# A decoder layer on one core: earlier opening loads for stick-breaking, the experts' last blocks in another order, buffers in shared memory

## The chip, the core and the metric

The kernel runs on one core of a Trainium2 chip. TensorE multiplies matrices, VectorE and ScalarE work on tiles in SBUF and PSUM, GpSimd and SyncE mostly issue transfers. The metric is the device time of one execution in microseconds, lower is better.

## The reference, cut to what matters

One layer of a hybrid decoder, for a prompt of 1024 tokens and 8 sampled tokens, width 1024, all in 32-bit floats:

```python
u = rmsnorm(x, g_mix);  z = u @ w_in          # q, k, v of 12 dilated heads and of 8 stick-breaking heads, two gates
# stick-breaking, per head (q, k of 64 columns), keys before the query only:
z = q @ k.T * hd ** -0.5 + bias
log_1mb = where(causal, -softplus(z), 0)
a = where(causal, exp(-softplus(-z) + suffix_sum(log_1mb) - log_1mb), 0);  o = a @ v
# merge, then experts (top 2 of 32, in blocks of 128 rows):
h = x + (sigmoid(ga) * (oa @ w_oa) + sigmoid(gb) * (ob @ w_ob)) @ w_out
y = (silu(xi @ w_gate[e]) * (xi @ w_up[e])) @ w_down[e]
# finish:
h = h + wt0 * y0 + wt1 * y1
h = h + sigmoid(rmsnorm(h, g_ple) @ w_pg) * (p @ w_pp);  out = rmsnorm(h, g_final)
```

For the sampled tokens (decode) stick-breaking runs over two pages of 128 cached keys and values each, found through a page table.

## The kernel before, in words

The program is a row of stages, each a block with a barrier of all engines at its end: norm, projection, decode (with six chunks of gate columns beside it), stick-breaking (with the other ten chunks of gates), dilated attention, merge, routing, experts, finish. A stage's first instructions on an engine can't run ahead of the barrier. There is no scheduler: the order on each engine is the order in which the functions are written.

Every product of 32-bit operands is made of three: `products` (lines 90 to 92) multiplies high by low, low by high and high by high parts. So each operand is first cut: ScalarE copies it to the rounded high part, VectorE subtracts to get the low part.

**decode_and_gates.** SyncE loads the cached keys, for each of 8 requests and 2 pages, to e_pk (lines 1168 and 1169), and then the value pages to the memory of c_kq. VectorE multiplies the key pages by the queries (1304) and reduces to scores (1308, semaphore e_s_full). SyncE then waits only for the last gate rows to be stored.

**stick_and_gates.** It works on four pairs of heads. load(p) (lines 470 to 473) is four transfers, q, k, v and the bias of a pair, to one of two buffers; load_gate(c) (477) loads one chunk of gate weights, waiting until the chunk before it is cut (s_wl_full). SyncE issues load(0), load_gate(0), load(1), load_gate(1). ScalarE loads its function table (567), cuts chunk 0 and chunk 1 (572), and only then reads the first scores into s_z (598). VectorE makes the low parts (629). TensorE makes scores (512), then a share of the gate products of each step (548). From then on the engines go step by step: ScalarE reads scores, VectorE masks, folds, scans, TensorE turns and multiplies by v.

**experts.** Blocks of 128 rows run through a pipeline, each with gate, up and down product. The parts named here by block: `gate`, `up`, `turn_hidden` (transposes the hidden tile x_hm to x_tph), `down` on TensorE; `high` (cuts weights, 2139), `high_hidden` (2149), `high_down` (2145), `output` (2155) on ScalarE; `low` (2202), `gated` (2207), `hidden` (2213), `hidden_T` (2219), `low_down` (2224) on VectorE. A down product waits for hidden_T of its block and for the low parts of its down weights. After the loop each engine runs `end`, which drains the last blocks and cuts the two halves of w_pg for finish (the calls with last + 1). GpSimd scatters each block's rows to ys. The down weights wd have a tensor of their own.

**finish.** Nine tiles of tokens. SyncE loads gain, p (f_pt) and h (f_h) of the first two tiles, w_pp, the other h, the last gain (lines 2343 to 2354). GpSimd loads the two expert rows of each token, y (f_y, 2371); two tiles have room, and the third waits for VectorE. VectorE mixes h and y (`mixed`, 2474), norms, and in `turned` (2495 to 2501) makes TensorE's operand from the transposed tile; ScalarE cuts w_pp (2452), VectorE makes its low part (2506). Before turned(1) VectorE waits for the last gain (gf_in). TensorE transposes (2382, 2388), then multiplies p by w_pp and the normed tile by w_pg.

Cut expert weights and their buffers (x_wg, x_wu and their parts) are held from routing to the end of the program in a stack of tensors that are placed from the right side of memory. u2, the normed tokens, is freed after routing.

## Time and profile before

| what | us |
|---|---|
| median of three runs (2101.54, 2101.57, 2108.4) | 2101.57 |
| the profiled execution | 2106.87 |
| its span | 2105.2 |
| TensorE busy | 1813.0 (86%) |
| VectorE busy | 1211.1 (58%) |
| ScalarE busy | 961.6 (46%) |
| GpSimd busy | 194.6 (9%) |

The profile is of one execution; its times are counted from the span's start. The barrier before stick-breaking opens at 579.4, the one before finish at 1932.6; the loop of the experts runs from about 1320. A share of busy time is an average over stages that differ, so what a wait costs is read where it stands. The idle time in brackets behind an instruction is that of its engine just before it, with what ended it. The granted clock of TensorE is given as a share of 2.4 GHz.

### The profile page before, as it was taken

How to read it: one execution, taken by the hardware profiler on the slowest of the kernel's cores; microseconds unless marked ns; L12 is line 12 of the kernel's file. 1: busy time of each engine (PE TensorE's matmuls, PEld its weight loads, DVE VectorE, ACT ScalarE, POOL GpSimd, SP SyncE). 2: the span in 40 equal slices, each digit the busy share in tenths (PEclk: the TensorE clock that was granted, in tenths of full speed). 3: DMA queues.
4: the chain of work that ended last, by engine and by line, in shares of the span. 5: the costliest groups of instructions: out<-in, count | busy, mean ns of one | idle time of the engine just before them, and what ended most of it. 6: DMA issues, size and time to landing. Idle time of an engine off the chain costs nothing. (4 is left out here: it accounts for less than half of the span.)

```text
span 2105.2 us, 27974 instructions
## 1 busy us (share of the span) xinstructions
PE 1813.0 (86%) x10016; PEld 1543.4 (73%) x10016; DVE 1211.1 (58%) x1587; ACT 961.6 (46%) x1351; POOL 194.6 (9%) x297
## 2 busy tenths in 40 slices
PE   5999999978978888776687993799999999994898
PEld 4999999978966666644477873588888888883685
DVE  5122222215158999642265326799999999993664
ACT  4111111111146776422454112577777787773464
POOL 0011111120000000000022000221111111111000
PEclk8999999987788999887589995899999999997899
DMA  3344434377045210140054322799999999993420
GB/s 121 111 120 120 120 120 120 100 213 226 31 139 158 67 56 31 68 134 2 21 168 156 130 101 81 298 391 377 375 381 380 380 377 379 377 389 144 155 89 31
DMA packets 153294, 380.93 MB, mean 181 GB/s; under 512 B 21667, under 2 KB 94995, under 8 KB 132740
## 3 DMA queue, kind: packets, MB, share of 16 engines
q1 hardware_dynamic: 116594, 308.16, 40.5%
q0 software_dynamic: 16864, 41.24, 6.4%
q10 hardware_dynamic: 19762, 30.56, 4.1%
q8 instruction: 45, 0.74, 0.1%
q14 instruction: 29, 0.24, 0.0%
HBM read 326.86 MB, written 77.37 MB: 192 GB/s over the span
## 5 line engine op out<-in xcount | busy, mean ns | idle before, releaser
L90 PE MATMUL p_acc<-uh,p_wl 128*128 128x344 f32 x720 | 235.0, 326 | 13.6 <-DVE ul L296 9.2
L92 PE MATMUL p_acc<-uh,p_wh 128*128 128x344 f32 x720 | 230.7, 320 | 0.0
L91 PE MATMUL p_acc<-ul,p_wh 128*128 128x344 f32 x720 | 230.6, 320 | 0.0
L308 DVE COPY p_zk<-p_tp 128x512 f32<-128x512 f32 (+1 forms) x90 | 44.2, 547 | 305.6 <-PE p_tp L229 305.6
L272 ACT ACTIVATE p_zc<-p_acc 128x344 f32<-128x344 f32 x90 | 41.2, 458 | 322.8 <-PE p_acc L92 322.8
L2202 DVE TENSOR_TENSOR x_wgl<-x_wg,x_wgh 128x2048 fp32r<-128x2048 f32 x66 | 148.3, 2288 | 21.2 <-ACT x_wgh L2139 19.2
L2202 DVE TENSOR_TENSOR x_wul<-x_wu,x_wuh 128x2048 fp32r<-128x2048 f32 x66 | 148.3, 2288 | 17.3 <-ACT x_wuh L2139 17.3
L2224 DVE TENSOR_TENSOR x_wdl<-x_wd,x_wdh 128x1024 fp32r<-128x1024 f32 x128 | 148.2, 1220 | 8.4 <-ACT x_wdh L2145 8.4
L90 PEld LDWEIGHTS p_acc<-uh,p_wl 128*128 128x128 f32 x720 | 135.6, 188 | 18.4 <-issue 15.0
L92 PEld LDWEIGHTS p_acc<-uh,p_wh 128*128 128x128 f32 x720 | 135.9, 189 | 0.0
L91 PEld LDWEIGHTS p_acc<-ul,p_wh 128*128 128x128 f32 x720 | 135.8, 189 | 0.0
L2145 ACT ACTIVATE x_wdh<-x_wd 128x1024 fp32r<-128x1024 f32 x128 | 124.8, 1059 | 0.0
L2139 ACT ACTIVATE x_wuh<-x_wu 128x2048 fp32r<-128x2048 f32 x64 | 118.7, 1907 | 1.3 <-PE x_U L92 1.3
L2139 ACT ACTIVATE x_wgh<-x_wg 128x2048 fp32r<-128x2048 f32 x64 | 119.0, 1917 | 0.0
L90 PE MATMUL x_Y<-x_wdh,x_hl 128*128 128x512 f32 x256 | 103.5, 404 | 7.0 <-DVE x_hl L2219 7.0
L90 PE MATMUL x_G<-x_wgh,x_xl 128*128 128x512 f32 x256 | 102.3, 400 | 4.7 <-DVE x_xl L2196 4.7
L90 PE MATMUL x_U<-x_wuh,x_xl 128*128 128x512 f32 x256 | 103.4, 404 | 0.0
L92 PE MATMUL x_G<-x_wgh,x_xh 128*128 128x512 f32 x256 | 102.9, 402 | 0.0
L91 PE MATMUL x_U<-x_wul,x_xh 128*128 128x512 f32 x256 | 102.1, 399 | 0.0
L91 PE MATMUL x_G<-x_wgl,x_xh 128*128 128x512 f32 x256 | 102.1, 399 | 0.0
L91 PE MATMUL x_Y<-x_wdl,x_hh 128*128 128x512 f32 x256 | 101.0, 394 | 0.0
L92 PE MATMUL x_Y<-x_wdh,x_hh 128*128 128x512 f32 x256 | 100.8, 394 | 0.0
(357 smaller groups left out, 4346.1 us busy)
## 6 DMA issues: line engine op xcount, KB each, us to landing
x_wg<-in_w_gate SPq DMA_DIRECT2D x64, 1024.0 KB, 7.0
x_wu<-in_w_up SPq DMA_DIRECT2D x64, 1024.0 KB, 7.6
x_wd<-in_w_down SPq DMA_DIRECT2D x32, 2048.0 KB, 12.2
zT<-p_zc ACTq DMA_DIRECT2D x30, 516.0 KB, 3.5
p_w<-in_w_in SPq DMA_DIRECT2D x30, 512.0 KB, 5.5
ztok<-p_zk POOLq DMA_DIRECT2D x30, 512.0 KB, 4.6
m_gate<-gT SPq DMA_DIRECT2D x16, 516.0 KB, 4.1
f_y<-ys POOLq DMA_DIRECT2D x16, 512.0 KB, 4.9
```

What stands on the lines that cost most here:

```text
L90: pe.matmul(out, w_low, m_high, start=first, stop=False)
L91: pe.matmul(out, w_high, m_low, start=False, stop=False)
L92: return pe.matmul(out, w_high, m_high, start=False, stop=last)
L272: act.activation(zc[:, b, s * NS:(s + 1) * NS], acc[b * NSPLIT + s][:, 0:NS], ACT.Copy).then_inc(zc_full, 1)
L308: dve.tensor_copy(zk[0:r, b, t0:t0 + m, :], tp[j % 2][0:r, 0:m, :]).then_inc(zk_full, 1)
L2139: act.activation(wh[:, HALVES[half], :], w[:, HALVES[half], :], ACT.Copy).then_inc(full, 1)
L2145: act.activation(wdh[:, k, :], wd[:, b, k, :], ACT.Copy).then_inc(dh_full, 1)
L2202: dve.tensor_tensor(wl[:, s, :], w[:, s, :], wh[:, s, :], ALU.subtract).then_inc(full, 1)
L2224: dve.tensor_tensor(wdl[:, k, :], wd[:, b, k, :], wdh[:, k, :], ALU.subtract).then_inc(dl_full, 1)
```

## The change

1. The first loads of stick-breaking (pair 0 and gate chunk 0) are issued in decode by SyncE, after the value pages, behind a wait for all sixteen key-page scores. They go to the key pages' memory, which is now allocated around both stages; q, k and v of pair 1, the gate weights and one of the two s_r buffers lie there too. Stick-breaking begins with load(1).
2. In the experts' `end`, TensorE runs down(last - 1) before up(last); ScalarE cuts w_pg's second half after high_hidden(last); VectorE runs hidden(last) after low_down(last, 1).
3. wd (experts) and h (finish) are views of u2's memory, which stays allocated to the end; the held weight buffers are allocated from the left side.
4. In finish, SyncE waits for both transfers of the first y before p1, h1 and w_pp, and for those of the second y before the other h; GpSimd waits for the first y before it issues the second.

```diff
# stick_and_gates
-        q = sb("s_q", [P, 2, SEQ])
...
-        bias = sb("s_bias", [P, 2, 2])
+        q = (g["opening"]["q"], g["opening"]["q1"])
...
+        bias = (g["opening"]["bias"], sb("s_bias", [P, 2]))
-        r = sb("s_r", [P, 2, SEQ])
+        r = (g["opening"]["r0"], sb("s_r", [P, SEQ]))
-        gw = sb("s_g_w", [P, KD, P])
+        gw = g["opening"]["gw"]
...
-            load(0)
-            load_gate(0)
             load(1)
             load_gate(1)
# decode_and_gates
-        PK = sb("e_pk", [P, DEC, PG, B_W])
+        PK = g["opening"]["pages"][:, :].rearrange("p (b x n) -> p b x n", b=DEC, x=PG)
...
+            o = g["opening"]
+            sp.wait_ge(es_full, DEC * PG)
+            sp.dma_start(o["q"][:, :], g["zT"][3 * CA, :, 0:SEQ]).then_inc(o["qkv_in"][0], 16)
+            sp.dma_start(o["k"][:, :], g["zT"][3 * CA + CB, :, 0:SEQ]).then_inc(o["qkv_in"][0], 16)
+            sp.dma_start(o["bias"][:, :], g["b_sb"][:, 0:2].broadcast_to([P, 2])).then_inc(o["qkv_in"][0], 16)
+            sp.dma_start(o["gw"][:, :, :], win_v[:, :, QKV + chunks * P:QKV + (chunks + 1) * P]).then_inc(o["gw_in"], 16)
+            sp.dma_start(o["v"][:, :, :], ztok[0:SEQ, :].rearrange("(t p) n -> p t n", p=P)
+                         [:, :, 3 * A_W + 2 * B_W:3 * A_W + 2 * B_W + P]).then_inc(o["qkv_in"][0], 16)
             for j in range(2):
                 sp.wait_ge(g_out[j], 16 * ((chunks + 1 - j) // 2))
# experts, end() of TensorE, ScalarE, VectorE
-        wd = sb("wd", [P, 2, KF, D])
+        wd = g["u2"][:, :, :].rearrange("p t d -> p (t d)")[:, 0:2 * KF * D].rearrange("p (b k n) -> p b k n", b=2, k=KF)
...
                 turn_hidden(last - 1)
+                down(last - 1, 0, np_ - 1)
                 up(last)
-                down(last - 1, 0, np_ - 1)
                 turn_hidden(last)
...
                 high(last + 1, wg, wgh, wg_in, g_full, gh_full)
-                high(last + 1, wu, wuh, wu_in, u_full, uh_full)
                 output(last - 1, 0, np_ - 1)
                 high_down(last, 1, np_ - 1)
                 high_hidden(last)
+                high(last + 1, wu, wuh, wu_in, u_full, uh_full)
                 output(last, 1, np_ - 1)
...
                 hidden_T(last - 1)
-                hidden(last)
                 for half in range(2):
                     low(last + 1, half, wg, wgh, wgl, gh_full, gl_full)
                 low_down(last, 1)
+                hidden(last)
                 hidden_T(last)
# finish
-        h = sb("h", [P, TT, D])
+        h = g["u2"]
...
                 load_h(t)
+                if t == 0:
+                    sp.wait_ge(y_in[0], 32)
             sp.dma_start(wpp, kp("w_pp")).then_inc(wpp_in, 16)
+            sp.wait_ge(y_in[1], 32)
             for t in range(2, TT):
                 load_h(t)
...
             for t in range(TT):
+                if t == 1:
+                    pool.wait_ge(y_in[0], 32)
                 need(pool, mix, 2 * (t - 1))
# build
-            return weights.enter_context(nc.sbuf_tensor(n, s, d, side="right"))
+            return weights.enter_context(nc.sbuf_tensor(n, s, d))
```

**SyncE between decode and stick-breaking.** Before, the last value page, the wait for the gate rows and the barrier, then both pairs:

```order
L1169 DMA c_kq<-in_cache_sb 128x512
L1071 UNCONDITIONAL_BRANCH [waits g_g_out1,g_g_out0]
L465 UNCONDITIONAL_BRANCH [waits barrier_Pool_Activation_PE_DVE_SP_release]
L470 DMA s_q<-zT 128x1024
L471 DMA s_k<-zT 128x1024
L472 DMA s_v<-ztok 128x8x128
L473 DMA s_bias<-in_b_sb 128x2
L477 DMA s_g_w<-in_w_in 128x8x128
L470 DMA s_q<-zT 128x1024
L471 DMA s_k<-zT 128x1024
L472 DMA s_v<-ztok 128x8x128
L473 DMA s_bias<-in_b_sb 128x2
L477 DMA s_g_w<-in_w_in 128x8x128 [waits s_wl_full] x2
```

Now (e_pk stands for every buffer in the key pages' memory: in the order below q, k, the bias, gate weights and v of the opening, then q, k, v of pair 1 and the gate weights of chunks 1 and 2):

```order
L1167 DMA c_kq<-in_cache_sb 128x512
L1199 DMA e_pk<-zT 128x1024 [waits e_s_full]
L1200 DMA e_pk<-zT 128x1024
L1201 DMA s_bias<-in_b_sb 128x2
L1202 DMA e_pk<-in_w_in 128x8x128
L1203 DMA e_pk<-ztok 128x8x128
L1069 UNCONDITIONAL_BRANCH [waits g_g_out1,g_g_out0]
L465 UNCONDITIONAL_BRANCH [waits barrier_Pool_Activation_PE_DVE_SP_release]
L470 DMA e_pk<-zT 128x1024
L471 DMA e_pk<-zT 128x1024
L472 DMA e_pk<-ztok 128x8x128
L473 DMA s_bias<-in_b_sb 128x2
L477 DMA e_pk<-in_w_in 128x8x128 [waits s_wl_full] x2
```

Five transfers moved from behind the barrier to before it, with a wait for the scores ahead of them, and pair 1 is the first thing behind the barrier.

**ScalarE at the experts' end.** Before:

```order
L2132 ACTIVATE x_sg<-x_G 128x512
L2149 ACTIVATE x_hh<-x_tph 128x512
L2138 ISA
L2139 ACTIVATE x_wgh<-x_wg 128x2048 x2
L2139 ACTIVATE x_wuh<-x_wu 128x2048 x2
L2155 ACTIVATE x_y<-x_Y 128x512 x2
L2145 ACTIVATE x_wdh<-x_wd 128x1024 x4
L2149 ACTIVATE x_hh<-x_tph 128x512
L2155 ACTIVATE x_y<-x_Y 128x512 x2
```

Now (u stands for wd in u2's memory):

```order
L2138 ACTIVATE x_sg<-x_G 128x512
L2155 ACTIVATE x_hh<-x_tph 128x512
L2144 ISA
L2145 ACTIVATE x_wgh<-x_wg 128x2048 x2
L2161 ACTIVATE x_y<-x_Y 128x512 x2
L2151 ACTIVATE x_wdh<-u 128x1024 x4
L2155 ACTIVATE x_hh<-x_tph 128x512
L2145 ACTIVATE x_wuh<-x_wu 128x2048 x2
L2161 ACTIVATE x_y<-x_Y 128x512 x2
```

The output of the last block but one (x_y) and the cut of the last down weights (x_wdh) moved ahead of the cut of w_pg's second half (x_wuh), which now stands behind the last hidden tile. On TensorE the down product of the last block but one likewise moved ahead of the up product of the last, and on VectorE the last x_hm moved from ahead of the low parts of w_pg's first half to behind the last down weights' low parts (x_wdl).

**SyncE at the head of finish.** Before:

```order
L2344 DMA f_gp<-in_g_ple 128x8
L2349 DMA f_pt<-in_p_prompt 128x256
L2346 DMA f_h<-h_kept 128x1024
L2349 DMA f_pt<-in_p_prompt 128x256
L2346 DMA f_h<-h_kept 128x1024
L2351 DMA x_wu<-in_w_pp 128x2x1024
L2346 DMA f_h<-h_kept 128x1024 x6
L2346 DMA f_h<-h_kept 8x1024
L2354 DMA f_gf<-in_g_final 128x1024
```

Now (u stands for h):

```order
L2350 DMA f_gp<-in_g_ple 128x8
L2355 DMA f_pt<-in_p_prompt 128x256
L2352 DMA u<-h_kept 128x1024
L2355 DMA f_pt<-in_p_prompt 128x256 [waits pool_dma_y_in0]
L2352 DMA u<-h_kept 128x1024
L2359 DMA x_wu<-in_w_pp 128x2x1024
L2352 DMA u<-h_kept 128x1024 [waits pool_dma_y_in1]
L2352 DMA u<-h_kept 128x1024 x5
L2352 DMA u<-h_kept 8x1024
```

Nothing changed places; two rows got a wait for y, and GpSimd's second y got the first of these waits too.

## Rows read from the trace of the kernel before

**Rows 1.** Busy time by stretch (start:end, length, engines, granted clock, DMA share, GB/s).

```profile
579.40:600.00 20.60, 10.10 (x40) 7.34 (x41) 2.79 (x4) 6.03 (x8) 0.47 (x2) 0.63 0.66 209
600.00:865.00 265.00, 229.68 (x1625) 181.32 (x1624) 237.57 (x409) 183.94 (x343) 0.00 (x0) 0.95 0.23 75
...
1906.00:1913.00 7.00, 0.03 (x1) 0.03 (x1) 5.39 (x6) 4.90 (x7) 1.38 (x2) 0.71 0.12 47
1913.00:1919.10 6.10, 6.10 (x14) 4.76 (x15) 4.24 (x2) 0.00 (x0) 0.00 (x0) 0.50 0.00 0
...
1932.60:1940.30 7.70, 0.69 (x2) 0.29 (x2) 0.04 (x1) 0.00 (x0) 2.22 (x4) 0.50 0.84 304
1940.30:1960.00 19.70, 4.27 (x19) 3.50 (x19) 12.13 (x14) 7.39 (x11) 2.10 (x4) 0.50 1.03 403
```

**Rows 2.** Order in time at the head of stick-breaking: SyncE, TensorE, ScalarE.

```profile
579.37 0.34 SPq L470 DMA_DIRECT2D s_q<-zT  x1
...
591.95 6.69 SPq L477 DMA_DIRECT2D s_g_w<-in_w_in  x2
...
587.99 2.08 PE L512 MATMUL s_S<-s_k,s_q 64*128 64x512 f32 x4 [12.28 <-DMA s_bias<-in_b_sb]
...
579.37 1.28 ACT L567 ACT_TABLE_LOAD   x1 [3.17 <-PEq L1071]
589.61 1.06 ACT L572 ACTIVATE s_g_wh<-s_g_w 128x1024 fp32r<-128x1024 f32 x1 [8.95 <-DMA s_g_w<-in_w_in]
595.92 1.06 ACT L572 ACTIVATE s_g_wh<-s_g_w 128x1024 fp32r<-128x1024 f32 x1 [5.26 <-DMA s_g_w<-in_w_in]
596.89 1.25 ACT L598 ACTIVATE s_z<-s_S,s_bias 128x512 f32<-128x512 f32 x2
```

**Rows 3.** Order in time on VectorE in decode: the last key-page reduction.

```profile
527.40 1.28 DVE L1308 TENSOR_REDUCE u<-e_pk 128x8 f32<-128x512 f32 x2
```

**Rows 4.** Order in time on TensorE at the end of the experts.

```profile
1893.80 0.63 PE L2090 MATMUL x_tph<-ident,x_hm 128*128 128x128 f32 x4
1894.18 0.48 PE L90 MATMUL x_U<-x_wuh,x_xl 128*128 128x512 f32 x1
...
1912.97 0.79 PE L90 MATMUL x_Y<-x_wdh,x_hl 128*128 128x512 f32 x1 [6.99 <-DVE x_hl L2219]
...
1921.23 0.40 PE L92 MATMUL x_Y<-x_wdh,x_hh 128*128 128x512 f32 x1
```

**Rows 5.** Order in time at the experts' end: VectorE, then ScalarE.

```profile
1895.67 0.68 DVE L2219 TENSOR_TENSOR x_hl<-x_tph,x_hh 128x512 fp32r<-128x512 f32 x1
...
1907.61 4.63 DVE L2224 TENSOR_TENSOR x_wdl<-x_wd,x_wdh 128x1024 fp32r<-128x1024 f32 x4 [2.45 <-ACT x_wdh L2145]
...
1912.76 4.48 DVE L2202 TENSOR_TENSOR x_wul<-x_wu,x_wuh 128x2048 fp32r<-128x2048 f32 x2
...
1906.52 3.89 ACT L2145 ACTIVATE x_wdh<-x_wd 128x1024 fp32r<-128x1024 f32 x4
1910.30 0.59 ACT L2149 ACTIVATE x_hh<-x_tph 128x512 fp32r<-128x512 f32 x1
```

**Rows 6.** Order in time at finish's head: VectorE, ScalarE, TensorE.

```profile
1940.26 2.61 DVE L2474 SCALAR_TENSOR_TENSOR f_h<-f_y,wt,f_h 128x1024 f32<-128x1024 f32 x2 [23.02 <-DMA f_y<-ys]
...
1954.73 2.29 DVE L2506 TENSOR_TENSOR f_wppl<-x_wu,f_wpph 128x2048 fp32r<-128x2048 f32 x1
...
1960.43 1.23 DVE L2495 TENSOR_TENSOR x_x<-f_tp,f_gp 128x1024 f32<-128x1024 f32 x1 [2.12 <-PE f_tp L2388]
...
1950.83 1.89 ACT L2452 ACTIVATE f_wpph<-x_wu 128x2048 fp32r<-128x2048 f32 x1
...
1975.90 1.05 PE L2388 MATMUL f_tp<-ident,x_wg 128*128 128x128 f32 x8
```

**Rows 7.** Transfers to landing: one issue group (KB each, median us), and the gate weights' tile.

```profile
f_y<-ys POOLq DMA_DIRECT2D x16, 512.0 KB, 4.9
...
DMA to landing us min/median/max: 3.6/3.8/8.2
```

More of the change, by code:

```diff
@@ L390, in stick_and_gates @@
         CHUNK = M * NSPLIT
-        q = sb("s_q", [P, 2, SEQ])
-        k = sb("s_k", [P, 2, SEQ])
-        v = sb("s_v", [P, 2, QT, P])
-        bias = sb("s_bias", [P, 2, 2])
+        q = (g["opening"]["q"], g["opening"]["q1"])
+        k = (g["opening"]["k"], g["opening"]["k1"])
+        v = (g["opening"]["v"], g["opening"]["v1"])
+        bias = (g["opening"]["bias"], sb("s_bias", [P, 2]))
         causal = sb("s_causal", [P, P])
@@ L413, in stick_and_gates @@
         tp_full, tp_read, o_full, o_read = map(sem, ("s_tp_full", "s_tp_read", "s_o_full", "s_o_read"))
-        qkv_in = [sem(f"s_qkv_in{b}") for b in range(2)]
-        gw_in = sem("s_g_w_in")
+        qkv_in = g["opening"]["qkv_in"]
+        gw_in = g["opening"]["gw_in"]
         g_out = [sem(f"s_g_out{j}") for j in range(2)]
@@ L469, in load @@
                 need(sp, o_full, (p_ - 1) * QT)
-                sp.dma_start(q[:, b, :], zT[CQ + p_, :, 0:SEQ]).then_inc(qkv_in[b], 16)
-                sp.dma_start(k[:, b, :], zT[CK + p_, :, 0:SEQ]).then_inc(qkv_in[b], 16)
-                sp.dma_start(v[:, b, :, :], ztv[:, :, COLV + p_ * P:COLV + (p_ + 1) * P]).then_inc(qkv_in[b], 16)
-                sp.dma_start(bias[:, b, :], g["b_sb"][:, 2 * p_:2 * p_ + 2].broadcast_to([P, 2])).then_inc(qkv_in[b], 16)
+                sp.dma_start(q[b][:, :], zT[CQ + p_, :, 0:SEQ]).then_inc(qkv_in[b], 16)
+                sp.dma_start(k[b][:, :], zT[CK + p_, :, 0:SEQ]).then_inc(qkv_in[b], 16)
+                sp.dma_start(v[b][:, :, :], ztv[:, :, COLV + p_ * P:COLV + (p_ + 1) * P]).then_inc(qkv_in[b], 16)
+                sp.dma_start(bias[b][:, :], g["b_sb"][:, 2 * p_:2 * p_ + 2].broadcast_to([P, 2])).then_inc(qkv_in[b], 16)
             def load_gate(c):
@@ L511, in scores @@
                     need(pe, z_full, z_first[st, c] - 1 + b)
-                    pe.matmul(S[:, b, 0:n], q[h, x, i * P:(i + 1) * P], k[h, x, c * HALF:c * HALF + n],
+                    pe.matmul(S[:, b, 0:n], q[x][h, i * P:(i + 1) * P], k[x][h, c * HALF:c * HALF + n],
                               start=True, stop=True).then_inc(s_full, 1)
@@ L531, in values @@
                         h = slice(b * HD, (b + 1) * HD)
-                        last = pe.matmul(O[st % 2][h, 0:P], v[:, p_ % 2, t, h], aT[:, b, t * P:(t + 1) * P],
+                        last = pe.matmul(O[st % 2][h, 0:P], v[p_ % 2][:, t, h], aT[:, b, t * P:(t + 1) * P],
                                          start=(t == 0), stop=(t == i), skip_group_check=True)
@@ L598, in _ @@
                         act.activation(z[:, u % ZB, c * HALF:c * HALF + n], S[:, b, 0:n], ACT.Identity, scale=SCALE,
-                                       bias=bias[:, st // QT % 2, b:b + 1]).then_inc(z_full, 1)
+                                       bias=bias[st // QT % 2][:, b:b + 1]).then_inc(z_full, 1)
                 if live(s, EXP):
@@ L649, in _ @@
                     dve.tensor_tensor_scan(w[:, u % WB, 0:n][:, ::-1], w[:, u % WB, 0:n][:, ::-1],
-                                           r[:, u % 2, 0:n][:, ::-1], 0.0, ALU.add, ALU.add).then_inc(cum_full, 1)
+                                           r[u % 2][:, 0:n][:, ::-1], 0.0, ALU.add, ALU.add).then_inc(cum_full, 1)
                 if live(s, FOLD):
@@ L658, in _ @@
                                       0x7FFFFFFF, None, ALU.bitwise_and).then_inc(w_full, 1)
-                    dve.tensor_scalar(r[:, u % 2, 0:n], z[:, u % ZB, 0:n], 0.0, None, ALU.max).then_inc(r_full, 1)
+                    dve.tensor_scalar(r[u % 2][:, 0:n], z[:, u % ZB, 0:n], 0.0, None, ALU.max).then_inc(r_full, 1)
                 if live(s, SCAN):
@@ L2577, in build @@
             "ztok_out0", "ztok_out1", "rows_moved", "y_out0", "y_out1", "y_in0", "y_in1")]
+        opening = {"qkv_in": [ctx.enter_context(nc.semaphore(f"s_qkv_in{j}")) for j in range(2)],
+                   "gw_in": ctx.enter_context(nc.semaphore("s_g_w_in"))}
         g["logit"] = sb("logit", [P, TT, NR])
@@ L2605, in build @@
                 project(nc, g)
-            decode_and_gates(nc, g, DECODE_GATES)
-            stick_and_gates(nc, g, DECODE_GATES)
+            with nc.sbuf_tensor("e_pk", [P, 8 * SEQ], F32) as shared, nc.sbuf_tensor("s_bias0", [P, 2], F32) as bias0:
+                part = [shared[:, n * SEQ:(n + 1) * SEQ] for n in range(8)]
+                by_tile = lambda t, n: t.rearrange("p (t n) -> p t n", t=n)
+                g["opening"] = {"pages": shared, "bias": bias0, "q": part[0], "k": part[1], "v": by_tile(part[2], QT),
+                                "gw": by_tile(part[3], KD), "q1": part[4], "k1": part[5], "v1": by_tile(part[6], QT), "r0": part[7], **opening}
+                decode_and_gates(nc, g, DECODE_GATES)
+                stick_and_gates(nc, g, DECODE_GATES)
             ul.__exit__(None, None, None)
@@ L2626, in build @@
             route(nc, g)
-        experts(nc, g)
-        finish(nc, g, lambda t: pp[t, :, :] if t < QT else psm, lambda t: yp[t, :, :] if t < QT else ysm)
-        weights.close()
+            experts(nc, g)
+            finish(nc, g, lambda t: pp[t, :, :] if t < QT else psm, lambda t: yp[t, :, :] if t < QT else ysm)
+            weights.close()
 _OUT = (("y_prompt", (1, SEQ, D)), ("y_sample", (DEC, 1, D)),
```

## Prediction, on record before the changed kernel's times were known

> **What bounds the kernel now.** I read the busy time by stage first, then the order in time around the three places that the change touches, one engine at a time, then the landing times of transfers. TensorE does most of the work, but each stage is closed by a barrier of all engines, so a wait at the head or the tail of a stage goes into the time whole. In the 20.6 us after the barrier that ends decode, TensorE is busy for 10.1 and VectorE for 2.8; in the 265 us of stick-breaking after it VectorE (237.6) and TensorE (229.7) work nearly all the time and pass units to one another in fixed steps, so whatever the head saves reaches the stage's end [rows 1]. The head waits for transfers: SyncE issues the first at 579.37, TensorE's first scores stand until 587.99 for the bias, ScalarE's first cut of gate weights until 589.61, its second cut until 595.92, and the first scores are read only behind that, at 596.89 [rows 2]. The second place is the last block of the experts: TensorE idles 6.99 us before the last down product, and then runs it at 1.2 GHz, 6.1 us at a granted clock of 0.50 [rows 1, 4]. The third is the head of finish, where VectorE's first work waits until 1940.26 for the second row of expert outputs [rows 6].
>
> **Stick-breaking's head.** The five transfers of pair 0 and of gate chunk 0 (four of 0.52 MB and the small bias) move to before the barrier, behind the last reduction that reads the key pages. That ends at 527.40 + 1.28 = 528.7 [rows 3], 50 us before the barrier; the last of them needed 589.61 - 579.37 = 10.2 us in the profile [rows 2], so they are in long before. Their issues cost nothing: SyncE has nothing left in decode but its wait for the gate rows. At the barrier SyncE now issues pair 1 at once, and gate chunk 1 behind it when chunk 0's low part is made. ScalarE loads its table to 580.65 (1.28 from 579.37), then cuts chunk 0; from that cut's start to the next gate load took 591.95 - 589.61 = 2.34 [rows 2], so gate chunk 1 is issued at about 583.0. It then stands on the queue behind pair 1 just as chunk 0 stood behind pair 0 in the profile, with the same bytes before it and the same start, so I let it land when chunk 0 did: 589.61 in place of 595.92, **6.3 us** earlier. ScalarE's reading of the scores follows its second cut directly, before and after. The bounds: this kind of load took 3.6 to 8.2 us from issue, median 3.8 [rows 7]. From 583.0 the slowest lands at 591.2 (gain 4.7), the median at 586.8; then TensorE's own gate products of the first step, which in the profile began with the end of that low part at 591.95 and now at 583.0, become the limit, and that gives at most 591.95 - 583.0 = 8.9. I take 6.3, because the case beside it in the same rows has the same bytes ahead.
>
> **The experts' last blocks.** TensorE's end now reads: hidden turned, down of the last block but one, up of the last, hidden turned, last down. The products are the same, 24 matmuls each, in 5.6 us (up and down together ran from 1894.18 to 1905.35, where the last turning began: 1912.97 - 6.99 - 0.63) [rows 4]. The new wait is for the low hidden part before the first of these downs: VectorE finishes it at 1895.67 + 0.68 = 1896.35, while TensorE was through with turning at 1894.43 (1893.80 + 0.63), so 2.0 us of idleness appear that the up product covered [rows 4, 5]. Queued behind it are the up product and the last hidden. Down ends at 1902.0 in place of 1905.35, so ScalarE's output of that block and its four cuts of the last down weights behind it (3.89 from 1906.52) come 3.3 earlier and end at 1907.1 [rows 4, 5]. Up ends at 1907.6. VectorE makes the four low parts (4.63 us, one behind each cut; they began 1.09 after the cuts) from 1904.4 to 1909.0, then the last hidden (put at 0.7, the low hidden part of the same size takes 0.68) to 1909.7. Turning (0.63), the high part (0.59) and the low part (0.68) with hand-offs make some 2.2. The last down starts at 1911.9 instead of 1912.97, a gain of 1.1. ScalarE's cut of the last finish weights now comes behind the high hidden part, at about 1911, and VectorE's two low parts (4.48 us from 1912.76 in the profile [rows 5]) behind its halves. They end near 1918, and the output, the scatter and the barrier come only after the last down, which ended about 1921.6 [rows 4]; so they cost nothing, and without that cover what passes the last down's end.
> What the clock does decides the rest. In the profile it was at 2.4 GHz until the 6.99 us idle stretch, fell in it, and the last down took 1912.97 to 1921.6, 8.65 us for work of 5.6 [rows 1, 4]. The idle time is now in three pieces, about 2.0, 2.1 and 1.7 us. If the clock falls only before the last down, that costs what it cost; if it falls already in the first piece, the next 6 us run at half speed, and up to 3.1 us are lost on a part of the path where only about 2 are free. I take **0.8** for the tail, the ends being -1.7 (it falls in the first piece and again at the end) and +4.1 (1.1 + 3.05, it never falls).
>
> **Finish's head.** SyncE issues gain, first p and first h, then waits for both halves of the first expert row (y) before p1, h1 and w_pp; then for the second y before the seven other h and the last gain. GpSimd waits for the first y before issuing the second. What this can save is the share of other transfers while the first y is under way. Until 1940.3 the queues moved 304 GB/s x 7.7 us = 2.34 MB [rows 1]; the first p, h and y are 1.70 MB; the other 0.64 MB at 403 GB/s are 1.6 us, the upper bound. A y pair usually lands 4.9 us after its issue [rows 7], which from 1933.7 is 1938.6, again 1.6 before 1940.26. The lower bound is 0: the second y stands behind the first on GpSimd's own queue, and SyncE's extra pieces behind the first h. I take **0.4**, nearer to the lower end for that reason.
> The Trainium skill ("DMA: Bandwidth & Descriptors", Queues, rings and completion order) says that every DMA engine takes turns between the queues with work. By that SyncE's queue moves as much as the first y, 1.05 MB, of which 0.65 is needed anyway, and the gain is 0.4 MB or 1.0 us, the whole sum 8.1; no row here splits those bytes.
> What becomes late: after the first y the engines stand for some 4.9 - 1.05/0.403 = 2.3 us before new bytes come. Then 3.8 MB (p1, h1, w_pp, and y pairs one and two) take 9.4 us: w_pp is in at about 1951.9, an estimate. ScalarE's cut of it began at 1950.83 and takes 1.89; its reader on VectorE began at 1954.73 [rows 6], so 1953.8 is still in time. The second y is in by 1947.7, and VectorE reads it at about 1952. The remaining h, the gain and a third y (4.8 MB, 11.9 us) end by 1963.8 at the latest. VectorE waits for that gain before turning row 1, begun at 1960.43 [rows 6]: up to 3.4 us late. From there to the next normalised row are 8.7 us, and TensorE took that row at 1975.90 [rows 6], so 6.7 us are free. It costs nothing as long as the gain lands before about 1967.
>
> **Memory.** The down weights and h lie in the old u buffer, held weights on the other side. No instruction is added, and no transfer is issued earlier by it; nothing in the rows gives it a price. I count 0.
>
> **Sum.** 6.3 + 0.8 + 0.4 = 7.5 us. The profiled execution took 2106.87 (span 2105.2), so it would take 2099.4; the median of the runs, 5.3 lower, becomes 2101.57 - 7.5 = **2094.1**. That is 0.36%; the measurement tells about 0.5%, 10.5 us, from no change.
>
> **Rivals.**
> *The clock holds at the experts' end.* Three idle pieces of about 2 us, none near 6.99; the last down then takes 5.6. Gain there 4.1, in all 10.8: 2090.8, just past 0.5%. For it: in the rows only the long stretch shows the fall. Against: the last piece comes after two others. Chance 0.22.
> The Trainium skill ("TensorE: Matmul & The Clock Gate", Why this matters for your kernels) asks that idle gaps between bursts of matmuls be kept short, since an idle array drops to half its clock; by it this rival is the likely case. No row of the kernel before shows how three short gaps so near each other fare.
> *Gate chunk 1 lands early.* At its median of 3.8 us the head gains up to 8.9: 2.6 more, 2091.5. For it: half of the ten loads of this kind took no longer [rows 7]. Against: pair 1 is still ahead on the queue. Chance 0.13, a third of it with another gain and past 0.5%.
> *The head gains least.* 4.7, the tail at -1.7 and finish at 0: 2098.6. Chance 0.15.
> *Slower: finish starves behind its waits.* At the rate of stick-breaking's head (209 GB/s [rows 1]) instead of 403, the 3.8 MB take 18.2 us and the 4.8 MB behind them 23: the gain lands at 1983.7, 16.7 after the 1967 from which it holds TensorE. That is 16.7 - 7.1 = 9.6 slower, 2111; it is slower than before from a landing after 1974. For it: both waits put a stop into the transfers. Against: this same stretch ran at 403 GB/s. Chance 0.06.
> *The change does not act at the head* (the loads still wait at the barrier): only 1.2 is left, 2100.4. Against: SyncE's program holds nothing else there. Chance 0.03.
>
> **Chances and range.** The forecast as it stands (2091.1 to 2096) has 0.41. Above 0.5% faster lie the first rival, a part of the second, and sums of upper ends: 0.27. Slower by over 0.5%: 0.05 of the starving, and 0.01 for the rest: 0.06. Within: 0.67. The range for 8 in 10 takes in the first rival with a little more, 10.8 + 2.6 = 13.4, at 2088, and at the other side the case of the least head and the change that does not act, at 2100.5.
>
> **What would show it.** Right, step by step: five loads issued near 529 in decode; the first scores within 2 us of the barrier; gate chunk 1's cut about 10 us behind the barrier and the first scores' reading right behind it; three idle pieces on TensorE at the experts' end; VectorE's first work in finish 7.3 us behind its barrier (7.7 in the profile); turning of row 1 waiting for the gain while TensorE keeps its pace. Wrong: an idle stretch on ScalarE before the second cut near 14 us; a granted clock of 0.50 already in the down product of the last block but one; a wait of TensorE for turned rows in finish; or stick-breaking as long from its barrier as it was.

## The result, and the profile after

| what | before | after |
|---|---|---|
| median of six runs each, us | 2103.96 | 2087.57 |
| lowest to highest | 2097.98 to 2114.59 | 2080.77 to 2094.42 |
| the profiled execution | 2106.87 | 2080.77 |
| its span | 2105.2 | 2079.1 |

The ratio is 0.9922, with a 95% interval of 0.9897 to 0.9947: 16.4 us faster, clear of the half per cent that can be told, and more than twice the 7.5 us of the forecast. The median lies just under the range. The two profiled executions are 26.1 us apart, one from above the median of before and the lowest of after, so the difference has to be read stage by stage.

**The head of stick-breaking** in the changed kernel, in order of time (start, duration, engine and line, out<-in):

```profile
525.04 0.34 SPq L1199 DMA_DIRECT2D e_pk<-zT  x1
...
575.85 0.34 SPq L470 DMA_DIRECT2D e_pk<-zT  x1
...
575.89 2.08 PE L510 MATMUL s_S<-e_pk 64*128 64x512 f32 x4 [3.70 <-PEq L1069]
...
577.15 1.06 ACT L570 ACTIVATE s_g_wh<-e_pk 128x1024 fp32r<-128x1024 f32 x1
...
579.49 7.70 SPq L477 DMA_DIRECT2D e_pk<-in_w_in  x2
...
584.46 1.06 ACT L570 ACTIVATE s_g_wh<-e_pk 128x1024 fp32r<-128x1024 f32 x1 [6.26 <-DMA e_pk<-in_w_in]
585.43 1.25 ACT L596 ACTIVATE s_z<-s_S,s_bias 128x512 f32<-128x512 f32 x2
```

The first loads are issued 50 us ahead of the barrier at 575.85; the first scores and the first cut follow it at once. The second cut, which began 16.55 us behind the barrier [rows 2], begins 8.61 behind it: 7.9 us, where 6.3 were forecast. Nothing of it is given back: from the barrier to the first score of the next stage it was 312.2 us, now 301.6. Of these 10.6 us some 3 are scatter: over all kernels below, the stretch takes 307.4 to 312.2 us with the first loads behind the barrier and 301.3 to 304.4 with the early ones, 309.8 and 302.4 on average, so the head is worth 7.4.

**The experts' end**: TensorE in order of time, then its stretches (start:end, length, engines' busy time, granted clock, DMA share, GB/s):

```profile
1874.21 0.49 PE L90 MATMUL x_Y<-x_wdh,x_hl 128*128 128x512 f32 x1 [2.34 <-DVE x_hl L2225]
...
1888.93 0.75 PE L2096 MATMUL x_tph<-ident,x_hm 128*128 128x128 f32 x4 [1.95 <-DVE x_hm L2219]
...
1891.27 0.49 PE L90 MATMUL x_Y<-x_wdh,x_hl 128*128 128x512 f32 x1 [1.59 <-DVE x_hl L2225]
```

```profile
1874.20:1882.00 7.80, 7.79 (x27) 6.31 (x28) 4.58 (x2) 2.54 (x3) 0.00 (x0) 0.78 0.45 171
1882.00:1889.00 7.00, 5.05 (x23) 3.85 (x22) 5.23 (x5) 4.45 (x6) 1.39 (x2) 1.00 0.12 47
...
1891.20:1894.00 2.80, 2.73 (x8) 2.19 (x9) 1.85 (x1) 2.72 (x2) 0.00 (x0) 0.65 0.00 0
1894.00:1898.60 4.60, 4.60 (x18) 3.39 (x16) 2.64 (x2) 0.00 (x0) 0.00 (x0) 0.84 0.00 0
```

The one idle stretch of 6.99 us [rows 4] is three, of 2.34, 1.95 and 1.59. Behind the first and behind the last the granted clock is between its two levels on average, 0.78 and 0.65: a part of each stretch runs at 1.2 GHz. Each of the two down products takes 7.3 us, where 5.6 would do at full clock. The last one starts 20.3 us behind the last gate product, 19.4 before, and is 1.3 us shorter than before; from the last gate product to the start of the last down matmul it was 27.7 us, now 27.2.

**The head of finish**: VectorE, then ScalarE.

```profile
1917.08 2.60 DVE L2485 SCALAR_TENSOR_TENSOR u<-f_y,wt,u 128x1024 f32<-128x1024 f32 x2 [20.43 <-DMA f_y<-ys]
...
1942.59 1.22 DVE L2506 TENSOR_TENSOR x_x<-f_tp,f_gp 128x1024 f32<-128x1024 f32 x1 [7.46 <-DMA f_gf<-in_g_final]
...
1928.91 1.91 ACT L2463 ACTIVATE f_wpph<-x_wu 128x2048 fp32r<-128x2048 f32 x1 [1.16 <-DMA x_wu<-in_w_pp]
```

SyncE's first issue is at 1909.57. The first mix comes 7.5 us behind it (7.7 before [rows 6]). Row 1 now waits 7.46 us for the last gain, and is turned 33.0 us behind the first issue instead of 27.8. TensorE took the next row 42.6 behind it, 43.3 before, so the wait is hidden, as forecast.

**What was not forecast** is in the experts' loop. Here are starts of gate products in the last block, first of the kernel before, then of the changed one:

```profile
1888.18 0.40 PE L90 MATMUL x_G<-x_wgh,x_xl 128*128 128x512 f32 x1
1888.41 0.40 PE L91 MATMUL x_G<-x_wgl,x_xh 128*128 128x512 f32 x1
1888.65 0.40 PE L92 MATMUL x_G<-x_wgh,x_xh 128*128 128x512 f32 x1
1888.88 0.40 PE L90 MATMUL x_G<-x_wgh,x_xl 128*128 128x512 f32 x1
1889.11 0.40 PE L91 MATMUL x_G<-x_wgl,x_xh 128*128 128x512 f32 x1
1889.35 0.40 PE L92 MATMUL x_G<-x_wgh,x_xh 128*128 128x512 f32 x1
1889.59 0.40 PE L90 MATMUL x_G<-x_wgh,x_xl 128*128 128x512 f32 x1
```

```profile
1865.80 0.39 PE L90 MATMUL x_G<-x_wgh,x_xl 128*128 128x512 f32 x1
1866.02 0.39 PE L91 MATMUL x_G<-x_wgl,x_xh 128*128 128x512 f32 x1
1866.25 0.39 PE L92 MATMUL x_G<-x_wgh,x_xh 128*128 128x512 f32 x1
1866.48 0.39 PE L90 MATMUL x_G<-x_wgh,x_xl 128*128 128x512 f32 x1
1866.70 0.39 PE L91 MATMUL x_G<-x_wgl,x_xh 128*128 128x512 f32 x1
1866.93 0.39 PE L92 MATMUL x_G<-x_wgh,x_xh 128*128 128x512 f32 x1
1867.16 0.39 PE L90 MATMUL x_G<-x_wgh,x_xl 128*128 128x512 f32 x1
```

Six steps take 1.41 us before and 1.36 after: 235 and 227 ns from start to start, at full clock in both (a granted clock of 1.00 in these stretches). The down products, of the same size, did not need the change. Here are some of the kernel before, three steps in 0.68 us:

```profile
1884.10 0.39 PE L90 MATMUL x_Y<-x_wdh,x_hl 128*128 128x512 f32 x1
1884.33 0.39 PE L91 MATMUL x_Y<-x_wdl,x_hh 128*128 128x512 f32 x1
1884.55 0.39 PE L92 MATMUL x_Y<-x_wdh,x_hh 128*128 128x512 f32 x1
1884.78 0.39 PE L90 MATMUL x_Y<-x_wdh,x_hl 128*128 128x512 f32 x1
```

Over the whole loop the gate products' mean is 233.8 ns before and 226.8 after, the up products' 233.5 and 227.9, and the down products' 227.3 and 227.9 (medians 232 and 227, 232 and 227, 227 and 227). TensorE is the bound there (in the profile of before it is busy for 533.9 us of the 544 from 1320 to 1864), so the loop, first gate product to last, falls from 563.8 to 555.4 us. Finish's gate products (f_gate, the normed tile by w_pg) fall from 233.1 to 227.0 ns too, and finish from 172.6 to 169.5 us.

The 26.1 us between the two profiles are then: 3.5 in decode, 10.6 in stick-breaking, 8.4 in the loop, 0.5 in the experts' end, 3.1 in finish. The 3.5 are not the change's: decode took 125.9 to 132.3 us in the fourteen kernels below, in no order that follows their code.

### The profile page after: what moved, and what is told of

Read it like the earlier page. It is cut to its first block and busy times, and to the rows that moved or that the text cites. A ratio compares the mean times of both kernels' runs of the same rounds, so it can differ in the third digit from the quotient of the medians.

```text
span 2079.1 us, 27974 instructions
## 1 busy us (share of the span) xinstructions
PE 1797.0 (86%) x10016; PEld 1537.8 (74%) x10016; DVE 1209.7 (58%) x1587; ACT 962.3 (46%) x1351; POOL 188.2 (9%) x297
## 5 line engine op out<-in xcount | busy, mean ns | idle before, releaser
L2230 DVE TENSOR_TENSOR x_wdl<-u,x_wdh 128x1024 fp32r<-128x1024 f32 x128 | 148.3, 1221 | 11.3 <-ACT x_wdh L2151 11.3
L2151 ACT ACTIVATE x_wdh<-u 128x1024 fp32r<-128x1024 f32 x128 | 124.9, 1060 | 0.0
L92 PE MATMUL x_U<-x_wuh,x_xh 128*128 128x512 f32 x256 | 100.2, 391 | 0.0
```

The source lines that it names most:

```text
L92: return pe.matmul(out, w_high, m_high, start=False, stop=last)
L2151: act.activation(wdh[:, k, :], wd[:, b, k, :], ACT.Copy).then_inc(dh_full, 1)
L2230: dve.tensor_tensor(wdl[:, k, :], wd[:, b, k, :], wdh[:, k, :], ALU.subtract).then_inc(dl_full, 1)
```

## The experiments

The question was whether placement makes the products faster, and what about it; then what each other part is worth. All were timed against the kernel before on their own chip.

**1. The placement alone.** From the changed kernel, loads, last blocks and waits put back:

```diff
+            load(0)
+            load_gate(0)
             load(1)
...
                 turn_hidden(last - 1)
-                down(last - 1, 0, np_ - 1)
                 up(last)
+                down(last - 1, 0, np_ - 1)
...
-            sp.wait_ge(y_in[1], 32)
```

> The change's memory placement alone: loads of stick-breaking behind the barrier, the experts' last blocks and finish's waits as before. Theory (placement changes how fast TensorE reads its moving operand): start-to-start of gate, up and finish-gate matmuls 227 ns in place of 232, the experts' loop some 8 us and finish some 2 us shorter, the median about 10 us below before. Rival (the faster matmuls of the changed kernel's profile are that execution's own, or come from the order of the loads): 232 ns and the time of before.

Measured: 2092.06 against 2103.28 us, ratio 0.9947 (0.9928 to 0.9967), 11.2 us faster. Gate products at 226.9 ns, finish's gate at 227.0; the loop takes 555.0 us, finish 169.7. Placement alone makes the larger part of the whole gain, and the rival is out.

**2. Thirty-two bytes ahead of the held weights, in the changed kernel.**

```diff
+            held("x_pad", [P, 8])
             for n in ("wg", "wu"):
```

> The changed kernel with 32 bytes put ahead of the held weights, nothing else. Theory (what counts is whether a buffer begins on a multiple of 64 bytes): gate, up and finish-gate back at 232 ns, the down product (227 in both kernels so far) at 232 too, as its buffers move as well: 8 + 4 + 2 us, some 14 us above the changed kernel. Rival (what counts is the side of memory or the distance between operands): 227 ns, the changed kernel's time.

Measured: 2087.01 us, ratio 0.9919 (0.9900 to 0.9937); 226.8 ns for gate, 228.0 for down, 226.8 in finish's gate. The theory of multiples of 64 bytes falls: here both operands of every product moved together, and nothing changed.

**3. The same pad in the kernel before.** There it moves the held weights, which lie at the upper end, towards the other tiles, which stay.

> The kernel before with 32 bytes put ahead of the held weights on their side, nothing else. Theory (multiples of 64 bytes): gate, up and finish-gate at 227 ns, some 10 us faster than before. Rival (side of memory): 232 ns, the time of before.

Measured: 2097.34 us, ratio 0.9966 (0.9948 to 0.9984), 5.9 us faster, where the theory asked for 10 and the rival for none:

```profile
1888.77 0.39 PE L90 MATMUL x_G<-x_wgh,x_xl 128*128 128x512 f32 x1
1889.00 0.39 PE L91 MATMUL x_G<-x_wgl,x_xh 128*128 128x512 f32 x1
1889.23 0.39 PE L92 MATMUL x_G<-x_wgh,x_xh 128*128 128x512 f32 x1
1889.45 0.39 PE L90 MATMUL x_G<-x_wgh,x_xl 128*128 128x512 f32 x1
```

The mean is 229.7 ns, between the two. Since moving both operands did nothing and moving one did something, the next theory was the distance between the two, that is the start address of the streamed operand minus that of the one loaded as weights. By the addresses that the allocator gave, x_wgh minus x_xh is 126560 before, 96 modulo 128; with the pad it is 64 modulo 128; in the changed kernel it is 0.

**4. The kernel before with 96 bytes**, which makes the distance 0 modulo 128.

```diff
+            held("x_pad", [P, 24])
             for n in ("wg", "wu"):
```

> The kernel before with 96 bytes put ahead of the held weights, nothing else (its held weights then begin on the same place modulo 128 as the hidden and token tiles that TensorE loads as the other operand). Theory (the distance of the two operands modulo 128 counts: 0 gives 227 ns, 64 gave 229.5, 32 and 96 give 232): 227 ns in gate, up and finish-gate, 10 us faster than before. Rival (it is the side of memory, of which 32 bytes gave a half by another way): 232 ns or anything between, and less than 6 us.

Measured: 2090.87 against 2103.53 us, ratio 0.9930 (0.9914 to 0.9947), 12.7 us. Gate 226.8, finish's gate 227.0 ns. Ninety-six unused bytes give the kernel before more than the forecast gave the whole change; the side of memory doesn't matter. The loop takes 555.7 us here although wd and h have tensors of their own, so laying them in u2's memory isn't needed for it; that part of the change has no run of its own.

**5. and 6. Moving the other operand in the changed kernel**: all tiles behind the held weights by 32 bytes, and then the two token tiles by 32 bytes, with 96 more behind them. The rest then lies 128 bytes further, not where it was, as the text ahead of that run has it; it moves together and keeps the distances within its products. The edit of the second (the first has the pad of 32 bytes alone):

```diff
+        sb("pad0", [P, 8])
         xh, xl = (sb(n, [P, KD, P], F32R) for n in ("xh", "xl"))
+        sb("pad1", [P, 24])
```

> The changed kernel with 32 bytes put between the held weights and the tiles behind them in the experts stage: token, hidden and cut down weights move by 32 bytes, the held weights stay. Theory (distance modulo 128): gate and up at 232 ns, the down product, both of whose operands move, at 227, finish's gate at 227 (its tiles don't move): 8 us above the changed kernel. Rival (the held weights' own place counts): 227 ns everywhere, the changed kernel's time.

> The changed kernel with the two token tiles alone (the operand that is loaded as weights in gate and up) moved by 32 bytes; every other buffer stays where it was. Theory (the distance between the two operands of a product): gate and up at 232 to 234 ns, down and finish's gate at 227, 8 us above the changed kernel. Rival (in the kernel with all these tiles moved it was another of them, written while TensorE reads): 227 ns.

Measured: 2091.85 us (ratio 0.9942, 0.9924 to 0.9961) and 2091.8 us (0.9958, 0.9940 to 0.9976), 4 us above the changed kernel's median where 8 were forecast, with intervals that overlap. In the stages it is clearer: the loop takes 564.2 and 564.7 us instead of 555.4, as long as before; 1.8 us of that come back at the experts' end. Gate at 233.4 and 232.9 ns; down at 228.5 and 228.8 (median 227 in both), its two operands having a distance of 0; finish's gate 227.0 in both. Of the second:

```profile
1878.61 0.40 PE L90 MATMUL x_G<-x_wgh,x_xl 128*128 128x512 f32 x1
1878.85 0.40 PE L91 MATMUL x_G<-x_wgl,x_xh 128*128 128x512 f32 x1
1879.08 0.40 PE L92 MATMUL x_G<-x_wgh,x_xh 128*128 128x512 f32 x1
1879.31 0.40 PE L90 MATMUL x_G<-x_wgh,x_xl 128*128 128x512 f32 x1
```

Moving what TensorE loads as weights slows gate and up, whose streamed operand stands still; in experiment 2 the same tiles moved by the same 32 bytes together with the streamed operand, and nothing slowed. So it is the distance of the two, and not the place of either.

**7. Finish in step modulo 128**, with the old order of last blocks. The p product (p by w_pp) ran at 232.7 ns before and 232.6 in the changed kernel; f_wpph and f_pTh are 224 apart modulo 256.

```diff
+        sb("pad0", [P, 24])
         gf = sb("gf", [P, D])
...
         st = sb("st", [P, 6, TT])
+        sb("pad1", [P, 8])
```

> The changed kernel with the experts' last blocks in the old order and, in finish, 96 bytes ahead of the last gain and 32 behind the statistics, so that both operands of the p product begin on the same place modulo 128. Theory (distance modulo 128): the p product, at 232 ns in every kernel so far, runs at 227; 108 of them make 0.6 us, which no timing can tell, so the time is that of the kernel with the old order of last blocks, some 2085 us. Rival: 232 ns stay.

Measured: 2087.93 us, ratio 0.9926 (0.9906 to 0.9946). The p product stays at 232.2 ns, and finish's gate, whose tiles the pads moved by 128, gets slower:

```profile
1999.96 0.40 PE L90 MATMUL f_gate<-x_wuh,f_uTl 128*128 128x512 f32 x1
2000.20 0.39 PE L91 MATMUL f_gate<-x_wul,f_uTh 128*128 128x512 f32 x1
2000.42 0.40 PE L92 MATMUL f_gate<-x_wuh,f_uTh 128*128 128x512 f32 x1
2000.66 0.39 PE L90 MATMUL f_gate<-x_wuh,f_uTl 128*128 128x512 f32 x1
```

232.7 ns, and finish takes 172.0 us, as before. A distance of 128 is as bad as 96 or 224: the theory modulo 128 was wrong, and the period is longer. All distances that gave 227 ns so far were multiples of 256.

**8. The old order of the experts' last blocks**, otherwise the changed kernel.

```diff
                 turn_hidden(last - 1)
-                down(last - 1, 0, np_ - 1)
                 up(last)
+                down(last - 1, 0, np_ - 1)
...
+                high(last + 1, wu, wuh, wu_in, u_full, uh_full)
                 output(last - 1, 0, np_ - 1)
...
+                hidden(last)
                 for half in range(2):
```

> The changed kernel with the experts' last blocks in the old order. Theory (the clock falls in the first and the last of the three idle pieces, which eats the order's gain): one idle stretch of 7 us on TensorE, and the time from the last block's hidden turning to the barrier within 1 us of the changed kernel's. Rival (the order is worth what the waits say, 3 us and more): 3 us slower.

Measured: 2084.91 us, ratio 0.9907 (0.9887 to 0.9928). One idle stretch again, and the last down product at half clock for 6 us:

```profile
1890.40 0.79 PE L90 MATMUL x_Y<-x_wdh,x_hl 128*128 128x512 f32 x1 [6.99 <-DVE x_hl L2225]
```

```profile
1883.00:1890.00 7.00, 0.41 (x4) 0.22 (x2) 4.97 (x5) 5.32 (x7) 1.38 (x2) 0.68 0.12 47
1890.00:1896.00 6.00, 5.60 (x14) 4.41 (x15) 4.67 (x3) 0.00 (x0) 0.00 (x0) 0.52 0.00 0
```

From the last gate to the last down product 27.1 us, with the new order 27.2; the median is 2.7 us below the changed kernel's, with intervals that overlap. The order is worth nothing that shows here: the wait that goes comes back as slow matmuls. It need not: in kernel 5, with the new order, the same stretch took 25.4 us. Its idle pieces are 2.18, 1.79 and 1.59 us; behind the first the clock stays full, behind the last it falls:

```profile
1885.80:1893.60 7.80, 7.78 (x34) 6.41 (x35) 4.49 (x2) 4.19 (x6) 0.07 (x1) 1.00 0.36 138
1901.30:1904.10 2.80, 2.80 (x7) 2.27 (x8) 1.94 (x1) 2.62 (x2) 0.00 (x0) 0.55 0.00 0
```

Over all kernels the stretch takes 26.0 to 27.7 us in the old order and 25.4 to 27.2 in the new.

**9. Without finish's waits.**

```diff
-                if t == 0:
-                    sp.wait_ge(y_in[0], 32)
...
-            sp.wait_ge(y_in[1], 32)
...
-                if t == 1:
-                    pool.wait_ge(y_in[0], 32)
```

> The changed kernel without finish's waits for y. Theory (the waits bring the first y 0.2 us, and the late last gain is hidden): the first mix 7.5 to 7.9 us behind the barrier, the turning of row 1 some 5 us earlier, the time within 1 us of the changed kernel. Rival (the waits are worth something): over 2 us slower than the changed kernel, or faster, if the late gain costs.

Measured: 2088.78 us, ratio 0.9923 (0.9905 to 0.9941). First mix 8.0 us behind the first issue (7.5 with the waits), row 1 turned at 28.2 instead of 33.0, finish 169.7 instead of 169.5. Over all kernels the first mix comes 7.7 to 9.2 us behind the first issue without the waits and 7.5 to 8.2 with them. The waits shift transfers, and nothing of it shows at the end.

**10. The first loads behind the barrier again.**

```diff
-            sp.wait_ge(es_full, DEC * PG)
-            sp.dma_start(o["q"][:, :], g["zT"][3 * CA, :, 0:SEQ]).then_inc(o["qkv_in"][0], 16)
...
+            load(0)
+            load_gate(0)
             load(1)
```

> The changed kernel with stick-breaking's first loads issued behind the barrier again. Theory: the stretch from the barrier to the second cut of gate weights grows from 8.6 to about 16.5 us, and the time by 6 to 8 us against the changed kernel. Rival (the head is given back inside the stage): the second cut comes later, stick-breaking as a whole is not longer.

Measured: 2092.05 us, ratio 0.9942 (0.9923 to 0.9961), 4.5 us above the changed kernel's median where 6 to 8 were forecast; the intervals overlap, so it is the stages that decide. The second cut starts 16.14 us behind the barrier, and the next stage's first score comes at 308.9 instead of 301.6. In this profile dilated attention, which no part touches, took 177.0 us from its first score to the first merge product, where 170.4 is what both kernels show and most others are within 1 us of that; such steps add to the scatter of the runs, how much of it is not shown.

**11. Gate chunk 1 early too**, with the old order of last blocks: what bounds the head now?

```diff
+            sp.dma_start(o["gw1"][:, :, :], win_v[:, :, QKV + (chunks + 1) * P:QKV + (chunks + 2) * P]).then_inc(o["gw1_in"], 16)
...
             load(1)
-            load_gate(1)
```

> The changed kernel with the old order of the experts' last blocks and with gate chunk 1 loaded in decode too, into the memory of the first relu buffer of stick-breaking. Theory (behind the change TensorE's first gate products at half clock are as late as chunk 1): chunk 1 is cut some 6 us earlier, the third score step starts at most 1 us earlier, stick-breaking is shorter by under 1 us. Rival (the second cut still bounds the head): 5 us shorter, some 2080 us.

Measured: 2083.26 us, ratio 0.9901 (0.9884 to 0.9919), the lowest median of all, but its interval overlaps those of the changed kernel and of the old order of last blocks (0.9907). The stages tell more:

```profile
582.62 2.00 ACT L572 ACTIVATE s_g_wh<-e_pk 128x1024 fp32r<-128x1024 f32 x2
...
584.53 1.24 ACT L598 ACTIVATE s_z<-s_S,s_bias 128x512 f32<-128x512 f32 x2
...
591.82 1.13 PE L509 MATMUL s_S<-e_pk 64*128 64x512 f32 x4
```

The barrier is at 581.32. Both cuts are done by 584.6 and the scores are read at once, 6.4 us earlier than in the changed kernel; yet TensorE's next scores start 10.5 us behind the barrier, as in the changed kernel (10.45), behind gate products that began at half clock (granted 0.50 up to 586, 0.64 from there to 592, then 1.00). The third scores start 16.0 us behind the barrier, 16.4 in the changed kernel. To the next stage: 301.6 us in both. The head is now bound by TensorE.

**12. Finish in step modulo 256**, with gate chunk 1 early.

```diff
+        sb("pad0", [P, 56])
         gf = sb("gf", [P, D])
```

> The kernel with gate chunk 1 loaded early, with 224 bytes ahead of finish's last gain and 32 behind its statistics: every pair of operands in finish then begins on the same place modulo 256. Theory after the run that aligned modulo 128 (a distance of 128 is as slow as 32; the period is 256): the p product at 227 ns for the first time, finish's gate, which that run slowed to 232, at 227; the time 0 to 1 us under the kernel with chunk 1 early, some 2083 us. Rival (the period is longer than 256, or another buffer counts): 232 ns in one of the two.

Measured: 2090.48 us, ratio 0.9938 (0.9919 to 0.9957). The p product falls to 229.3 ns for the first time (median 228), finish's gate is back at 226.7:

```profile
2000.14 0.39 PE L90 MATMUL f_gate<-x_wgh,f_uTl 128*128 128x512 f32 x1
2000.37 0.39 PE L91 MATMUL f_gate<-x_wgl,f_uTh 128*128 128x512 f32 x1
2000.60 0.39 PE L92 MATMUL f_gate<-x_wgh,f_uTh 128*128 128x512 f32 x1
2000.82 0.39 PE L90 MATMUL f_gate<-x_wgh,f_uTl 128*128 128x512 f32 x1
```

Finish is the shortest of all, 169.2 us. A period of 256 bytes fits every distance so far, though the p product doesn't quite reach 227; why is not shown. The forecast of the time failed: dilated attention took 177.4 us in this profile, and the median is 7 above the kernel it was built from; that this stage is the cause in the other runs too is not shown.

The stages side by side, each worked out from the starts of rows of its own profile (us): from the barrier to the second cut, and to the next stage's first score; from the first gate product of the experts to the last; finish from SyncE's first issue to the end of the span. The distance is that of gate's two operands, in bytes modulo 256.

| kernel | second cut | to next stage | loop | finish | distance | gate ns |
|---|---|---|---|---|---|---|
| before | 16.55 | 312.2 | 563.8 | 172.6 | 96 | 233.8 |
| the change | 8.61 | 301.6 | 555.4 | 169.5 | 0 | 226.8 |
| 1 placement alone | 16.39 | 309.1 | 555.0 | 169.7 | 0 | 226.9 |
| 2 change, all moved 32 | 8.72 | 301.4 | 555.6 | 169.5 | 0 | 226.8 |
| 3 before, 32 bytes | 16.34 | 311.5 | 558.6 | 170.5 | 64 | 229.7 |
| 4 before, 96 bytes | 16.15 | 307.4 | 555.7 | 170.6 | 0 | 226.8 |
| 5 other tiles moved 32 | 8.61 | 301.4 | 564.2 | 169.4 | 224 | 233.4 |
| 6 token tiles moved 32 | 9.47 | 304.4 | 564.7 | 169.6 | 224 | 232.9 |
| 7 finish modulo 128 | 8.66 | 304.3 | 555.2 | 172.0 | 0 | 226.7 |
| 8 old last blocks | 8.83 | 301.5 | 555.7 | 169.8 | 0 | 226.8 |
| 9 no waits in finish | 8.87 | 304.4 | 555.3 | 169.7 | 0 | 226.8 |
| 10 loads behind barrier | 16.14 | 308.9 | 555.2 | 169.5 | 0 | 226.7 |
| 11 chunk 1 early | 2.26 | 301.6 | 555.5 | 169.8 | 0 | 226.8 |
| 12 finish modulo 256 | 2.26 | 301.3 | 555.4 | 169.2 | 0 | 226.8 |

No version is shown to beat the changed kernel.

## Why the prediction was wrong

The step that failed is **Memory**: "nothing in the rows gives it a price. I count 0." It is the largest term. Placement alone took 11.2 us off the median (experiment 1), and its stages say the same: 8.4 to 8.8 us in the experts' loop and 2.8 in finish. That step looked at instructions added and transfers moved, and not at how fast an unchanged instruction runs. It was also wrong that no row bore on it: in the profile of before the down products, whose operands happened to have a distance of 0, ran at 227.3 ns, and the gate and up products, of the same size and at the same clock, at 233 to 234. Those 6 ns, times 1536 gate and up products (768 each), are 9 us, and they were to be read there. No rival held this case either.

By the other steps:

- *Stick-breaking's head*: right in mechanism, its term too small. 7.5 to 7.9 us at the second cut, and 7.4 to 10.6 at the next stage, where 6.3 were forecast; the second cut lies within the bounds of 4.7 to 8.9. Chunk 1 landed 5.0 us after its issue, not 6.6: the case taken from the profile had pair 1's loads behind it on the queue, and here little followed; that this is why was not tried. The upper bound was the right kind: in experiment 11 TensorE's gate products decide.
- *The experts' last blocks*: three idle pieces as forecast, but the clock fell behind the first and the last, so the term is -0.1 (experiment 8) to 0.5 us where 0.8 was taken. What failed in it is the start of the last down product, forecast 1.1 us earlier and 0.9 later instead, because the down product ahead of it ran partly at 1.2 GHz; the fall costs each of the two 1.7 us, not 3.05. The rival in which the clock holds is out. By the rule of the Trainium skill that was set beside it ("TensorE: Matmul & The Clock Gate", Why this matters for your kernels), gaps this short should have kept the clock; here it was below full speed behind gaps of 2.34 and 1.59 us, and it held behind one of 2.18 (kernel 5). Ahead of the gap of 2.34 TensorE had turned for 0.6 us behind its last product, and ahead of that of 1.59 it had idled 1.95 us and turned for 0.75. Where the first piece kept the clock, the last down started 0.9 us earlier, near the forecast.
- *Finish's head*: right. 0.2 in the first profile and 0.5 by experiment 9 at the first mix, against 0.4, though none of it shows at the end of finish; row 1 is turned 4.8 to 5.2 us late for the gain instead of up to 3.4, and the 6.7 us of room hide it. The starving rival is out. The term of 1.0 by the Trainium skill's rule on queues ("DMA: Bandwidth & Descriptors", Queues, rings and completion order) is not borne out by these 0.2 to 0.5; no run here splits those bytes.
- *The sum*: by the stages the three terms that were priced came to about 8 us instead of 7.5, and the term of 0 to some 11. That the three come out so near is partly luck: the head was put too low and the experts' end too high. The measured 16.4 is a little below the whole sum, within what the runs scatter. Times alone can't split the three: with each put back, the median moved by 4.5 us up (head), 2.7 down (last blocks) and 1.2 up (finish), all with intervals that overlap the changed kernel's.

## What to carry to other kernels

When a change moves buffers, compare the start-to-start time of matmuls of one size across the kernel before pricing it at zero; products that run 2 to 3% slower than others of the same shape at the same clock are a row to be explained. Here it paid to make the starts of the streamed and the loaded operand agree modulo 256 bytes, with a pad of under 256 bytes. Where a wait is shortened by splitting it, read the granted clock behind each piece before counting the time as won.

## What the runs showed that was not expected

Matmuls of 128x512 elements in 4-byte types start, at full clock, every 226.7 to 227.1 ns in the two gate products when the two operands' starts differ by a multiple of 256 bytes, every 229.7 at 64, and every 232 to 234 at 96, 128 or 224 (means over a stage). The down and up products at a distance of 0 have a median of 227 too, with means of 227.2 to 228.8.

One stage of every kernel goes through all distances by itself: the products of the merge with w_out (r_acc, of the same size), whose loaded operand has rows of 4128 bytes. In the profile of before, at full clock, they start every 230.2 ns at a distance of 0, every 230.8 at 64, and every 232.8 to 233.5 at each of the other six multiples of 32, 192 among them; the other kernels show much the same. So this too stood in the trace from the start. That 0 gives 230 there and not 227 is not explained; the distance changes every three products.

The Trainium skill ("TensorE: Matmul & The Clock Gate", Step-by-step: what each phase is for) says that TensorE reads its two operands through independent ports, so that loading the next weights takes nothing from the running product; in these runs the time of a product does depend on where its two operands lie to one another, and the measurement decides. Why it does is not shown. The 344-column products of the projection and the gates run at 157.4 ns in all fourteen kernels (the gates 157.1 to 157.7). Their distances go through all eight multiples of 32 as well, and split by distance the gates' products at full clock start every 156 to 159 ns, those at 0 no faster than the rest: the effect is not seen in them.
